# Scores of causal attention in two groups of query tiles instead of one, with another placement in PSUM

## What was changed

The four query tiles of a call are made in two groups, (0, 1) and (2, 3). For each group come all its products, then its mask, and only then the next group. Tile 0 moves from the bank of tile 2 to the bank of tile 1. The mask of tiles 0 and 2, one matmul of 256 columns before, is now two of 128, so a call has eight mask matmuls and not six. Within a group the order is tile by tile, both heads of each. In MLA the rotary operands of tiles 0, 1 and 2 are read from partitions 32u, those of tile 3 from 64 + 32u (before: tiles 1 and 3 from 32u, tiles 0 and 2 from 64 + 32u; copies lie in both places). `maxima`, `exps` and `normalise` follow the new order of the list `SCORES`, and a maximum of tile 0 or 1 waits for the first group's mask alone.

```diff
--- before.py
+++ after.py
@@ -30,9 +30,7 @@
 PLACE = (0, 512, 1024, 896)
 BY_ACT = (1, 3)
 
-
-SCORES = ((0, 1, 0), (1, 1, 0), (0, 2, 0), (0, 0, 384), (1, 2, 0), (1, 0, 384), (0, 3, 0), (1, 3, 0))
-HOST, LAST = (2, 1, 2, 3), (0, 1, 0, 3)
+SCORES = ((0, 0, 0), (0, 1, 128), (1, 0, 0), (1, 1, 128), (0, 2, 0), (1, 2, 0), (0, 3, 0), (1, 3, 0))
 
 BANDS = [(j, i) for j in range(NT) for i in (j, j + 1) if i < NT]
 
@@ -526,29 +524,30 @@
 
 
 
-            def scores(s, p, products, ready):
-
-                bs = {(u, i): take(("score", s, p, u, i)) for i in (1, 2, 3) for u in range(2)}
-                places = {(u, i): (bs[u, HOST[i]], c0) for u, i, c0 in SCORES}
-                for n, (operands, order) in enumerate(products):
-                    for u, i in order:
-                        b, c0 = places[u, i]
-                        cols = 128 * (i + 1)
-                        e.wait_ge(*free(b), *ready)
-                        pe.matmul(PS[b][:, c0:c0 + cols], *operands(u, i, cols), start=n == 0 and i != 0, stop=False)
-                e.wait_ge(by_dve.at("mask"))
-                twice = MKB[:, :].unsqueeze(1).broadcast_to([128, 2, 128])
-                for (u, i), b in bs.items():
-                    if i == 2:
-                        o, m = PS[b][:, 256:512].rearrange("p (a k) -> p a k", a=2), twice
-                    else:
-                        o, m = PS[b][:, 128 * i:128 * i + 128], MKB[:, :]
-                    pe.matmul(o, IDB[:, :], m, start=False, stop=True).then_inc(*done(scores_full, s, p, u, i))
-                    give(b, (by_act, ("exp", s, p, u, LAST[i])))
-
-
-            paired = [(u, i) for i in (1, 2, 0, 3) for u in range(2)]
-            fourfold = [(u, i) for i in (3, 2, 0, 1) for u in range(2)]
+            def scores(s, p, products, ready, masked=True):
+
+                for blocks in ((0, 1), (2, 3)):
+                    bs = {(u, i): take(("score", s, p, u, i)) for i in blocks[-2 if blocks[0] else -1:] for u in range(2)}
+                    bs.update({(u, 0): bs[u, 1] for u in range(2) if (u, 1) in bs})
+                    places = {(u, i): (PS[bs[u, i]], c0) for u, i, c0 in SCORES if i in blocks}
+                    for n, (operands, order) in enumerate(products):
+                        for u, i in order(blocks):
+                            b, c0 = places[u, i]
+                            cols = 128 * (i + 1)
+                            e.wait_ge(*free(bs[u, i]), *ready)
+                            pe.matmul(b[:, c0:c0 + cols], *operands(u, i, cols), start=n == 0 and i != 1, stop=False)
+                    e.wait_ge(by_dve.at("mask"))
+                    for u, i, c0 in SCORES:
+                        if i in blocks:
+                            ins = pe.matmul(places[u, i][0][:, c0 + 128 * i:c0 + 128 * i + 128], IDB[:, :], MKB[:, :], start=False, stop=i != 0)
+                            if i:
+                                ins.then_inc(*done(scores_full, s, p, u, i))
+                    for (u, i), b in bs.items():
+                        if i:
+                            give(b, (by_act, ("exp", s, p, u, i)))
+
+            def alternate(blocks):
+                return [(u, i) for i in blocks for u in range(2)]
 
             def turn(s, p, Ps):
                 P = Ps[p % len(Ps)]
@@ -765,7 +764,7 @@
                         ins.then_inc(*done(psum_full, "cmp", a))
                         for u, b in enumerate(bs):
                             give(b, (by_dve, ("cmp", a, u)))
-                    scores("nsa", x, [(lambda u, i, n: (QT[half(u), a, tile(i)], KS[c][half(u), 0:n]), paired)], ready)
+                    scores("nsa", x, [(lambda u, i, n: (QT[half(u), a, tile(i)], KS[c][half(u), 0:n]), alternate)], ready)
                 elif kind == "turn":
                     if x == 7:
                         c_turn(3)
@@ -847,7 +846,7 @@
 
                 def turned_part(x):
                     def operands(u, i, n):
-                        r = 64 * (i in (0, 2)) + 32 * u
+                        r = 64 * (i == 3) + 32 * u
                         return QRT[r:r + 32, x, tile(i)], KRT[r:r + 32, 0:n]
 
                     return operands
@@ -860,7 +859,7 @@
                         proj_T((s, "pq", x), [(w_q[:, :, h, 0:64], 64 * j) for j, h in enumerate(hs)], CQ, c_ready, (by_act, (s, "pq", x)))
                         proj_T((s, "pk", x), [(w_kv[:, :, h, 0:64], 64 * j) for j, h in enumerate(hs)], CK, c_ready, (by_dve, (s, "pk", x)))
                     elif kind == "score":
-                        scores(s, x, [(nope, paired), (turned_part(x), fourfold)], [by_act.at(s, "pq", x), by_dve.at(s, "pk", x), by_dve.at(s, "ckr"), by_act.at(s, "qt", 3), by_dve.at(s, "qt", 3)])
+                        scores(s, x, [(nope, alternate), (turned_part(x), alternate)], [by_act.at(s, "pq", x), by_dve.at(s, "pk", x), by_dve.at(s, "ckr"), by_act.at(s, "qt", 3), by_dve.at(s, "qt", 3)])
                     elif kind == "turn":
                         turn(s, x, P)
                     elif kind == "value":
@@ -944,8 +943,8 @@
                 if kind == "job":
                     fox_job(x)
                 elif kind == "score":
-                    scores(s, x, [(lambda u, i, n: (f_QT[half(u), x, tile(i)], f_KT[half(u), x, 0:n]), paired),
-                                  (lambda u, i, n: (CB[0][:, tile(i)], MB[u][:, 0:n]), paired)],
+                    scores(s, x, [(lambda u, i, n: (f_QT[half(u), x, tile(i)], f_KT[half(u), x, 0:n]), alternate),
+                                  (lambda u, i, n: (CB[0][:, tile(i)], MB[u][:, 0:n]), alternate)],
                            [by_act.at(s, f"q{x}"), by_dve.at(s, f"k{x}"), by_dve.at(s, "mb", x, 1)])
                 elif kind == "turn":
                     turn(s, x, P)
@@ -1041,9 +1040,9 @@
                     n = 128 * (i + 1)
                     if p >= len(Ps):
                         after(turned_full, s, p - len(Ps), 4)
-                    weights(scores_full, s, p, u, HOST[i])
-                    e.wait_ge(by_dve.at("max", s, p, u, LAST[i]))
-                    act.activation(P[:, u, OFF[i]:OFF[i] + n], bank["score", s, p, u, HOST[i]][:, c0:c0 + n], ACT.Exp,
+                    weights(scores_full, s, p, u, max(i, 1))
+                    e.wait_ge(by_dve.at("max", s, p, u, max(i, 1)))
+                    act.activation(P[:, u, OFF[i]:OFF[i] + n], bank["score", s, p, u, max(i, 1)][:, c0:c0 + n], ACT.Exp,
                                    bias=sm[:, 4 * u + i:4 * u + i + 1], accum_out=sm[:, 8 + 4 * u + i:9 + 4 * u + i]).then_inc(
                         *by_act.next("exp", s, p, u, i))
 
@@ -1504,8 +1503,8 @@
             def maxima(s, p, sm):
 
                 for u, i, c0 in SCORES:
-                    e.wait_ge(scores_full.at(s, p, u, HOST[i]))
-                    ve.reduce_max(sm[:, 4 * u + i:4 * u + i + 1], bank["score", s, p, u, HOST[i]][:, c0:c0 + 128 * (i + 1)], AX.X,
+                    e.wait_ge(scores_full.at(s, p, u, max(i, 1)))
+                    ve.reduce_max(sm[:, 4 * u + i:4 * u + i + 1], bank["score", s, p, u, max(i, 1)][:, c0:c0 + 128 * (i + 1)], AX.X,
                                   negate=True).then_inc(*by_dve.next("max", s, p, u, i))
 
             def normalise(s, p, Ps, sm, gate=None):
```

## The computation

```python
def _dense_causal(q, k, v, scale, cum=None):
    def one_block(n):                      # BLOCK = 128 queries
        start = n * BLOCK
        q_blk = lax.dynamic_slice_in_dim(q, start, BLOCK, axis=1)
        q_pos = start + jnp.arange(BLOCK)
        s = jnp.einsum('bqhd,bkhd->bhqk', q_blk, k, preferred_element_type=jnp.float32) * scale
        if cum_t is not None:              # fox
            c_q = lax.dynamic_slice_in_dim(cum_t, start, BLOCK, axis=2)
            s = s + c_q[..., :, None] - cum_t[:, :, None, :]
        s = jnp.where(k_pos[None, :] <= q_pos[:, None], s, NEG_INF_2)
        p = jax.nn.softmax(s, axis=-1).astype(v.dtype)
        return jnp.einsum('bhqk,bkhd->bqhd', p, v)
```

## Baseline

| | before |
|---|---|
| time, median of 3 runs (lowest to highest) | 1844.84 us (1844.25 to 1846.33) |
| the profiled execution's own time; its span | 1844.84 us; 1843.0 us |
| TensorE (PE) busy | 1793.6 us, 97% |
| VectorE (DVE) busy | 930.1 us, 50% |
| ScalarE (ACT) busy | 746.6 us, 41% |
| GpSimd (POOL) busy | 622.4 us, 34% |
| mean granted TensorE clock | 0.996 of full speed |
| chain that ended last | PE 87%, DVE 8%, ACT 3%, DMA 1% |
| of it, matmuls of the scores (L538); their mask (L546) | 6%; 1% |

### One profiled run, no edit

One profiled execution on the slowest core, in us unless ns is written; L12 is line 12 of the kernel. 1 busy time (PEld: TensorE's weight loads), 2 busy tenths in 40 slices (PEclk: granted clock), 3 DMA queues, 4 the chain that ended last, 5 costly groups with the idle time before them and its releaser, 6 DMA issues.

```text
span 1843.0 us, 24862 instructions
## 1 busy us (share of the span) xinstructions
PE 1793.6 (97%) x9996; PEld 1450.8 (79%) x9996; DVE 930.1 (50%) x1976; ACT 746.6 (41%) x1617; POOL 622.4 (34%) x296
## 2 busy tenths in 40 slices
PE   7999999999999999999999999999999999999997
PEld 5787877788888888889777788888777777887776
DVE  5557767554211101144867366665634243666764
ACT  5333455454331222244445344553343233445452
POOL 4333421144444443433312333333332324332222
PEclk9999999999999999999999999999999999999999
DMA  5322311043433332324212232212322222321211
GB/s 178 90 76 69 92 47 35 23 149 106 120 96 103 92 109 86 94 81 105 56 37 73 88 95 69 69 58 80 103 70 59 79 69 86 96 59 41 56 59 69
DMA packets 215172, 148.45 MB, mean 81 GB/s; under 512 B 51969, under 2 KB 197393, under 8 KB 215057
## 3 DMA queue, kind: packets, MB, share of 16 engines
q1 hardware_dynamic: 210160, 135.27, 26.3%
q10 hardware_dynamic: 4896, 11.60, 1.7%
HBM read 144.74 MB, written 2.10 MB: 80 GB/s over the span
## 4 chain that ended last, share of the span: by engine, by line
PE 87%; DVE 8%; ACT 3%; DMA 1%; issue 1%; POOL 0%; ACTq 0%; DVEq 0%; SPq 0%
PE PS L394 23%; PE PS L396 22%; PE PS L395 22%; PE PS L538 6%; PE PS L486 6%; PE PS L569 4%; DVE X L1461 1%; ACT sq L1028 1%; PE PS L704 1%; DVE XTl L1469 1%; DVE X L1475 1%; PE PS L546 1%; PE PS L919 1%; PE PS L898 1%; PE PS L725 0%
## 5 line engine op out<-in xcount | busy, mean ns | idle before, releaser
L2030 POOL TENSOR_TENSOR Wl<-Wr,Wh 128x1024 fp32r<-128x1024 f32 (+5 forms) x292 | 622.2, 2144 | 1186.4 <-ACT Wh L975 1186.0
L394 PE MATMUL PS<-XTl,Wh 128*128 128x512 f32 (+1 forms) x1096 | 413.6, 377 | 10.9 <-DVE XTl L1469 9.4
L396 PE MATMUL PS<-XTh,Wh 128*128 128x512 f32 (+1 forms) x1096 | 408.8, 373 | 0.0
L395 PE MATMUL PS<-XTh,Wl 128*128 128x512 f32 (+1 forms) x1096 | 408.6, 373 | 0.0
L975 ACT CAST Wh<-Wr 128x1024 fp32r<-128x1024 f32 (+5 forms) x292 | 267.9, 938 | 177.4 <-PE PS L396 133.7
L394 PEld LDWEIGHTS PS<-XTl,Wh 128*128 128x128 f32 x1096 | 207.2, 189 | 54.8 <-issue 12.8
L396 PEld LDWEIGHTS PS<-XTh,Wh 128*128 128x128 f32 x1096 | 207.1, 189 | 36.6
L395 PEld LDWEIGHTS PS<-XTh,Wl 128*128 128x128 f32 x1096 | 207.2, 189 | 34.8
L394 PE MATMUL PS<-Wl,XTh 128*128 128x512 f32 (+2 forms) x608 | 228.4, 376 | 3.4 <-DVE XTl L1469 1.8
L396 PE MATMUL PS<-Wh,XTh 128*128 128x512 f32 (+2 forms) x608 | 224.8, 370 | 0.0
L395 PE MATMUL PS<-Wh,XTl 128*128 128x512 f32 (+2 forms) x608 | 224.7, 370 | 0.0
(11 more groups left out here) (317 smaller groups left out, 2441.2 us busy)
## 6 DMA issues: line engine op xcount, KB each, us to landing
Wr<-in_w_in SPq DMA_DIRECT2D x38, 512.0 KB, 3.8
Wr<-in_fox_w_in SPq DMA_DIRECT2D x32, 512.0 KB, 4.1
Wr<-in_w_ffn_gate SPq DMA_DIRECT2D x22, 512.0 KB, 3.9
Wr<-in_w_ffn_up SPq DMA_DIRECT2D x22, 512.0 KB, 3.9
Wr<-in_w_ffn_down SPq DMA_DIRECT2D x22, 512.0 KB, 3.6
Wr<-in_swa_w_in SPq DMA_DIRECT2D x20, 512.0 KB, 4.0
Wr<-in_mla_w_in SPq DMA_DIRECT2D x16, 512.0 KB, 4.6
Wr<-in_mla_w_out SPq DMA_DIRECT2D x16, 512.0 KB, 3.4
```

The source lines that it names most:

```text
L394: pe.matmul(o, l[0], r[1], start=start, stop=False)
L395: pe.matmul(o, l[1], r[0], start=False, stop=False)
L396: return pe.matmul(o, l[0], r[0], start=False, stop=stop)
L2030: raw.tensor_tensor(l[:, 0:m], r[:, 0:m], h[:, 0:m].bitcast(F), sub).then_inc(*weight_lo.next(i))
```

## Measured

Change in run time: +0.94%.

| | before | after |
|---|---|---|
| time, median (lowest to highest) | 1844.55 us (1843.96 to 1846.33) | 1862.34 us (1861.24 to 1862.67) |
| ratio, 95% interval | | 1.0094 (1.0077 to 1.0111) |
| span of the profiled execution | 1843.0 us | 1859.9 us |
| PE busy | 1793.6 us | 1812.7 us |

A forecast was written before the change was run, and what follows sets the result against it. TensorE was taken to bound the kernel where the change acts. Added 16 x 0.18 + 32 x 0.1 + 32 x 0.1 = 9.3 us, less 2.5 us of waits, was given as about 6.5 us more: 1851.3 us, range 1845 to 1858 us.

The forecast's parts named there:

- The bound: TensorE where the change acts: busy for 97% of the span, so its own added time goes into the end in full.
- The price of another change of operands: Each call changes between kinds of operands and back once more, where a half-filled array waits: about 0.1 us, 32 calls.
- The masks: Two more mask matmuls a call: 0.18 us if count decides, nothing if columns do; 0.1 us taken, 32 calls.
- The rotary product: In MLA, tiles 0 and 1 share row groups: 128 columns more, at most 0.24 us; 0.18 us taken, 16 calls.
- The gain: Exponentials start some 2 us earlier; about half of 5 us of TensorE's waits for queries and fox's bias rows returns: 2.5 us.

## Looking back

### Why the kernel became slower, and which steps of the prediction held

**The main cause.** Two groups make TensorE go through its kinds of operands twice in each call, and each stage (the matmuls of one kind in one group) has a fixed price beside its columns. In the changed kernel a stage of the first product, whose operands have 64 partitions, takes 0.85 us for 384 columns on each half of the array and 1.70 us for 896. That is 1.66 ns a column and about 0.21 us that each stage costs whatever its size; 1280 columns in one stage give 2.34 us by this, and the kernel before took 2.36 us. A stage of masks has a fixed part of about 0.1 us (0.33 us for four masks, 0.22 us for two). So a second group costs 0.31 us in each of the 16 calls of the first block and of fox. In MLA the rotary product pays a second fixed part as well, and 128 more columns run one after another: 0.74 us in each of 16 calls. The sum, 16.8 us, is about as large as the whole difference between the spans, 16.9 us. With the four tiles put back in one group, and the new order, masks and places kept, a call took 2.91 us in the first block and 4.41 us in MLA, where the kernel before took 2.91 and 4.40 us, and the kernel 1847.9 us. With three groups a call of the first block took another 0.31 us more and the kernel 1887.5 us.

**What the fixed part is.** The weight loads of the changed kernel show it (start, us, load, count), at the change from masks to the next group's first product:

```profile
981.34 0.10 PEld L542 LDWEIGHTS PS<-MKB,IDB 128*128 128x128 bf16 x1
981.54 0.19 PEld L538 LDWEIGHTS PS<-KT,QT 64*128 64x128 f32 x2
```

and, in fox, at the change from the bias product (96 partitions) to the masks (128 partitions), the load and the matmul that uses it:

```profile
1401.11 0.10 PEld L542 LDWEIGHTS PS<-MKB,IDB 128*128 128x128 bf16 x1
...
1401.22 0.22 PE L542 MATMUL PS<-MKB,IDB 128*128 128x128 bf16 x1
```

In fox the load for the mask starts 0.11 us ahead of its matmul, together with the start of the product's last matmul (both at 1401.11 us). From masks to the product of 64 partitions, the load starts at 981.54 us and its matmul at 981.55 us in the timeline: nothing was loaded ahead, and the last mask matmul had begun at about 981.40 us, 0.15 us before the load, where the masks follow one another by 0.055 us. The changes from 64 to 32 and from 32 to 128 partitions look alike: the load starts 0.30 us behind the last matmul of 256 columns (980.06 to 980.36 us, 980.91 to 981.22 us), where the next matmul of the same product follows by 0.22 us. So each of the three changes has a gap of about 0.09 us. A product in fp32 also starts slowly: its second matmul of 128 columns follows the first by 0.21 us (979.51 to 979.72 us), and the one after by 0.11 us. Gap and slow start together are about 0.2 us for a stage in fp32, and the gap alone is about 0.1 us for a stage of masks in bf16. Why the load comes so late, the traces don't show. The price was not tied to a change of number format: MLA's change from 64 to 32 partitions stays in fp32, and the rotary product of tiles 0 and 1 takes 0.86 us, where 384 columns at 1.66 ns make 0.64 us. Nor was it paid wherever one kind of matmul followed another, as the change from 96 to 128 partitions in fox shows. The bias product and the masks, before and then after:

```profile
1391.96 1.26 PE L538 MATMUL PS<-MB,CB 96*128 96x256 bf16 x8
1393.06 0.61 PE L546 MATMUL PS<-MKB,IDB 128*128 128x128 bf16 x6
```

```profile
1400.88 0.50 PE L538 MATMUL PS<-MB,CB 96*128 96x128 bf16 x4
1401.22 0.39 PE L542 MATMUL PS<-MKB,IDB 128*128 128x128 bf16 x4
...
1403.24 0.93 PE L538 MATMUL PS<-MB,CB 96*128 96x384 bf16 x4
1404.01 0.39 PE L542 MATMUL PS<-MKB,IDB 128*128 128x128 bf16 x4
```

The bias product in two stages takes 0.34 + 0.77 = 1.11 us, against 1.10 us in one.

**The bound.** The prediction said that TensorE bounds this part, so that its added time goes into the end in full. That held. From the start of the first MLA layer's first call to the end of its last, 97.7 us became 102.7 us: 8 x 0.74 us of added work less the 0.9 us by which a wait fell. That the whole program's 16.9 us comes within 0.1 us of the 16.8 us in the calls is partly luck: 1.8 us of shorter waits and about 2 us lost outside the calls cancel.

**The price of another change of operands** is the step that failed. The prediction took 0.1 us for each call, by an estimate from what parts of a call take above their columns, and applied it once. The traces show 0.2 us in the first product of every call and as much again in MLA's rotary product. The half-filled array that it gave as the reason was its guess, and no run shows it. It also divided the whole 2.36 us of the first product by its 1280 columns and took 1.84 ns for a column, where 1.66 ns and a fixed 0.21 us were in it. The trace of the kernel before shows a part of the fixed price: in the rotary product tile 3's first matmul started 0.53 us ahead of its second, of as many columns, and the second 0.43 us ahead of the next tile's on the same partitions.

**The masks** were taken at 0.1 us a call, for a greater count. The size was right, 0.11 us, but not the reason: eight masks in one group take 0.55 us, as six did, and what costs is the second stage of masks.

**The rotary product** was taken at 0.18 us more a call, because tiles 0 and 1 share row groups (their operands lie in the same partitions, while tile 3's lie in others). It took 0.44 us more. Sharing by itself costs 0.01 us: with all four tiles in one group the rotary product took 1.50 us against 1.49 us, as TensorE ran tile 3 beside tiles 0 and 1, ahead of tile 2, which stands before it in the program. It is the edge of the group, with the masks behind tiles 0 and 1, that keeps tile 3 from running beside them: about 0.2 us for 128 columns more in turn, and 0.2 us for a second stage.

**The gain** was taken at 2.5 us: exponentials that start some 2 us earlier and give back half of 5 us of waits. The first exponential of MLA's first pair starts 2.6 us after its call's first matmul, where it started 4.5 us after it, so that the 2 us held; the last ones wait again for the second group. ScalarE's timeline after, with the idle time ahead in brackets:

```profile
911.13 0.37 ACT L1045 ACTIVATE P<-PS,sm 128x128 f32<-128x128 f32 x1 [1.99 <-DVE sm L1507]
...
914.11 0.58 ACT L1045 ACTIVATE P<-PS,sm 128x384 f32<-128x384 f32 x1 [1.26 <-DVE sm L1507]
```

The next pair's scores waited 0.9 us less in each MLA layer, 1.8 us in all, and fox's wait of 1.5 us stayed. After that it is VectorE's copy of the next keys, behind TensorE's own projection, that ends the wait, and an earlier exponential can win no more there. In the other calls TensorE had no wait that an earlier softmax could shorten. So the direction held, and the size was missed: a loss of 9.3 us was forecast in the calls and 16.8 us came, against a gain of 1.8 us; about 2 us of the measured 17.8 us lie where the change does nothing. The forecast's net of 6.5 us is also 0.3 us below what its own terms give, 9.3 - 2.5 = 6.8 us, which changes nothing in the account.

### What to carry to other kernels

Where TensorE has no idle time, cutting its work into finer stages so that another engine can start earlier can cost at each stage; here it was 0.21 us for a stage in fp32 and 0.1 us for a stage of masks. Count the changes between operands of 128, 64 and 32 partitions (the one from 96 to 128 cost nothing here, 1.11 against 1.10 us), and price one from two stages of unlike size, by slope and remainder, not by dividing one stage by its columns. Where they cost, keep products of one kind together, and split only the call whose early result ends a wait. Look in the chain (the work that ended last, followed back) for what ends the wait next, as the gain stops there.

### What the runs showed of the hardware beyond that

TensorE did not keep the order of the program between operands on different partitions: in the rotary product of all four tiles in one group, with the order 0, 1, 2, 3, tiles 0 to 2 on partitions 32u and tile 3 on 64 + 32u, the first matmuls of tile 3 started at 965.50 us, beside the first ones of tile 1, and those of tile 2 only at 965.92 us, and the rotary product took 1.50 us where 896 columns in turn would have taken about 1.7 us (an estimate from 0.21 us and 1.66 ns a column). The weight load of tile 3 started at 965.50 us too, 0.01 us behind the first matmuls of tile 1.

And medians of kernels with nearly equal calls (4.41 and 4.42 us in MLA) came apart by some 3 us, 1847.9 and 1851.3 us, with the granted clock: with one group TensorE waited 1.9 us for queries, and its granted clock fell to 0.50 for 3.4 us right behind, so that a product of 2.36 us took 4.05 us. As long a wait in the second MLA layer of the same execution had no such fall behind it (granted clock 1.00 from 1683 to 1692 us), so that the wait alone does not explain the fall.
